# Transposing raw x and applying the first norm afterwards, in a hybrid gMLP, attention and PEER kernel

## What was changed

x is transposed as it lands. VectorE multiplies the transposed rows in PSUM by the norm's weights, which in this layout are one number a partition and block (`gain_cols`, now with the first norm's weights too). TensorE spreads the reciprocal root over the partitions by a product of ones and a diagonal, and VectorE multiplies the transposed rows by it; high and low part are then formed from SBUF. VectorE takes half of the sum of squares. The extension arrives as 128 rows of half the width, is transposed ahead of the first product, and its products begin after chunk 3, not chunk 2. The broadcast of the first weight row is gone; the other small loads of GpSimd start after the twelfth split. TensorE multiplies constants 4 times before the first transpose and 3 times before the first product.

```diff
-EXT_AFTER = 2
+EXT_AFTER = 3
+LOADS_AFTER = 12
+WARM = (4, 3)
@@ sync
             sp.dma_start(x[:], a["x_win"]).then_inc(x_in[0], DONE)
-            sp.dma_start(gain[:], a["mix0"].partition_broadcast(P)).then_inc(gain0_in, DONE)
             sp.dma_start(ident[:], a["ident"]).then_inc(ident_in, DONE)
+            sp.dma_start(gain_cols[:], a["gain_cols"]).then_inc(gain_cols_in, DONE)
+            sp.dma_start(x_ext[:], a["x_ext"]).then_inc(x_in[1], DONE)
             for n in range(CHUNKS):
-                if n == 1:
-                    sp.dma_start(x_ext[0:EXT, :], a["x_ext"]).then_inc(x_in[1], DONE)
@@ gpsimd
+            pool.wait_ge(hi_done, LOADS_AFTER)
-            for to, name in ((iota, "iota"), (mask, "mask"), (sink, "sink"),
-                             (gain_cols, "gain_cols"), (q_bias, "q_bias")):
+            for to, name in ((iota, "iota"), (mask, "mask"), (sink, "sink"), (q_bias, "q_bias")):
                 pool.dma_start(to[:], a[name]).then_inc(const_in, DONE)
...
-            load_gain("ffn0", 2 * HALVES)
+            pool.dma_start(gain[:], a["ffn0"].partition_broadcast(P)).then_inc(gain_in, DONE)
@@ scalar
-            norm_stats(N_WIN)
+            act.wait_ge(x_in[0], DONE)
+            nc.scalar.activation(h[:, half_cut(0)], x[:, half_cut(0)], ACT.Square,
+                                 accum_out=ssq[:, N_WIN, 0:1]).then_inc(ssq_done, 1)
             norm_root(N_WIN, 1)
+            act.wait_ge(x_in[1], DONE)
+            nc.scalar.activation(h_ext[:], x_ext[:], ACT.Square, accum_out=ext_ssq[:]).then_inc(ext_ssq_done, 1)
             split_hi(0)
-            for half in range(HALVES):
-                evict_hT_hi(half)
+            evict_hT_hi(0)
             split_hi(1)
-            norm_stats(N_EXT)
-            norm_root(N_EXT, 2)
+            act.wait_ge(ext_sum_mm, 1)
+            nc.scalar.activation(ext_rstd[:], ps[:, 7, 0:EXT], ACT.Sqrt, scale=1.0 / D,
+                                 bias=eps[:]).then_inc(std_done, 1)
             nc.scalar.preload_act_table(ACT.Gelu)
-            for n in range(2, AHEAD):
-                split_hi(n)
+            split_hi(2)
+            evict_hT_hi(1)
+            split_hi(3)
@@ vector
+            def xT_gain(half):
+                dve.wait_ge(tr_done, half + 1)
+                blocks = slice(half * HALF_BLOCKS, (half + 1) * HALF_BLOCKS)
+                seq.add(nc.vector.tensor_tensor(
+                    xT[:, blocks, :], ps[:, half, :].rearrange("p (c t) -> p c t", t=P),
+                    gain_cols[:, 0, blocks].unsqueeze(2).broadcast_to([P, HALF_BLOCKS, P]), ALU.mult))
+
+            def scale_xT(half):
+                blocks = slice(half * HALF_BLOCKS, (half + 1) * HALF_BLOCKS)
+                nc.vector.tensor_tensor(
+                    xT[:, blocks, :], xT[:, blocks, :],
+                    ps[:, 3, 0:P].unsqueeze(1).broadcast_to([P, HALF_BLOCKS, P]), ALU.mult).then_inc(xT_done, 1)
...
-            norm_rstd(N_WIN, 1)
-            dve.wait_ge(gain0_in, DONE)
-            normalise(N_WIN, rows_in(N_WIN), h_done)
+            nc.vector.tensor_tensor_reduce(h[:, half_cut(1)], x[:, half_cut(1)], x[:, half_cut(1)], 1.0, 0.0, ALU.mult,
+                                           ALU.add, ssq[:, N_WIN, 1:2]).then_inc(ssq_done, 1)
...
+            xT_gain(0)
+            norm_rstd(N_WIN, 0)
+            rstd_on_diagonal(N_WIN)
+            dve.wait_ge(ext_ssq_done, 1)
+            nc.vector.tensor_scalar(diag[:, 0, :], ident[:], ext_ssq[:], None, ALU.mult).then_inc(ext_diag_done, 1)
+            xT_gain(1)
+            dve.wait_ge(bcast_mm, 1)
+            seq.wait()
+            scale_xT(0)
             split_lo(0)
-            for half in range(HALVES):
-                evict_hT_lo(half)
+            evict_hT_lo(0)
             split_lo(1)
-            norm_rstd(N_EXT, 2)
-            normalise(N_EXT, rows_in(N_EXT), h_done)
-            for n in range(2, AHEAD):
-                split_lo(n)
+            scale_xT(1)
+            split_lo(2)
+            evict_hT_lo(1)
+            dve.wait_ge(std_done, N_EXT + 1)
+            nc.vector.reciprocal(ext_rstd[:], ext_rstd[:]).then_inc(rstd_done, 1)
+            split_lo(3)
+            dve.wait_ge(rstd_done, N_EXT + 1)
+            for c in range(DC):
+                at_col = c % HALF_BLOCKS * P + c // HALF_BLOCKS * EXT
+                ins = nc.vector.scalar_tensor_tensor(hT_ext[:, c, :], ps[:, 2, at_col:at_col + EXT], gain_cols[:, 0, c:c + 1],
+                                                     ext_rstd[:], ALU.mult, ALU.mult)
+            ins.then_inc(hT_ext_done, 1)
@@ tensor
+            def keep_busy(times):
+                for _ in range(times):
+                    nc.tensor.matmul(ps[:, 6, 0:QUARTER], ones[:].broadcast_to([P, P]), ones[:].broadcast_to([P, QUARTER]),
+                                     start=True, stop=True, skip_group_check=True)
+
+            pe.wait_ge(consts_set, 2)
+            keep_busy(WARM[0])
             pe.wait_ge(ident_in, DONE)
-            transposes(h, h_done, 0)
-            pe.wait_ge(hT_lo_done, HALVES)
+            pe.wait_ge(x_in[0], DONE)
+            for c in range(DC):
+                half, at_col = c // HALF_BLOCKS, c % HALF_BLOCKS * P
+                mm = nc.tensor.transpose(ps[:, half, at_col:at_col + P], x[:, c * P:(c + 1) * P], ident[:])
+                if at_col == HALF - P:
+                    mm.then_inc(tr_done, 1)
+            pe.wait_ge(x_in[1], DONE)
+            for c in range(HALF_BLOCKS):
+                mm = nc.tensor.transpose(ps[:, 2, c * P:(c + 1) * P], x_ext[:, c * P:(c + 1) * P], ident[:])
+            mm.then_inc(tr_done, 1)
+            pe.wait_ge(diag_rstd_done, 1)
+            nc.tensor.matmul(ps[:, 3, 0:P], ones[:].broadcast_to([P, P]), rstd_diag[:], start=True, stop=True,
+                             skip_group_check=True).then_inc(bcast_mm, 1)
+            pe.wait_ge(ext_diag_done, 1)
+            for j in range(2):
+                mm = nc.tensor.matmul(ps[:, 7, 0:EXT], ones[:].broadcast_to([P, P]), diag[:, 0, j * EXT:(j + 1) * EXT],
+                                      start=j == 0, stop=j == 1, skip_group_check=True)
+            mm.then_inc(ext_sum_mm, 1)
+            keep_busy(WARM[1])
             for g in range(V_GROUPS):
...
+                    if n < PER_GROUP and n % 2 == 0:
+                        pe.wait_ge(hT_lo_done, n // 2 + 1)
                     win_products(n, q, bank)
                     if n < EXT_AFTER:
                         continue
                     if n == EXT_AFTER:
-                        pe.wait_ge(h_done, 2 * HALVES)
-                        for c in range(DC):
-                            mm = nc.tensor.transpose(ps[:, 2, c * EXT:(c + 1) * EXT], h_ext[0:EXT, c * P:(c + 1) * P],
-                                                     ident[0:EXT, 0:EXT])
-                        mm.then_inc(tr_done, 1)
                         pe.wait_ge(hT_ext_done, 1)
```

More of the change, by code:

```diff
@@ L117 @@
 BIAS_MASK_AT = 8
-CONSTS = 5
+CONSTS = 4
 ATT_ROWS = 5
@@ L189, in build @@
         rstd_diag = take("rstd_diag", [P, P])
-        gain_cols = take("gain_cols", [P, 3, DC])
+        gain_cols = take("gain_cols", [P, 4, DC])
         q_bias = take("q_bias", [P, 2, 2 * PEER_HEADS])
@@ L263, in build @@
                                     ("v_ext", [P, V_HALF], F32))
-        x_ext, h_ext, bias_rows = within(e0, e0 + 12 * KB, ("x_ext", [P, D], F32), ("h_ext", [P, D], F32),
-                                         ("bias_rows", [2 * BIAS_ROWS, HALF], F32))
+        x_ext, h_ext, bias_rows, xT, ext_rstd, ext_ssq = within(
+            e0, e0 + 12 * KB, ("x_ext", [P, HALF], F32), ("h_ext", [P, HALF], F32),
+            ("bias_rows", [2 * BIAS_ROWS, HALF], F32), ("xT", [P, DC, P], F32),
+            ("ext_rstd", [P, EXT], F32), ("ext_ssq", [P, 1], F32))
         kv_sb, kT, aq_sb, aqT, probs, probsT, attT, xq, xg = within(
@@ L284, in build @@
         x_in = [sem("x_in_win"), sem("x_in_ext")]
-        (ident_in, token_sum_in, gain0_in, gain_in, bias_rows_in, const_in, ws_rows_in, ws_in, keys_in, last_u_in,
+        gain_cols_in, xT_done, ext_ssq_done, ext_diag_done, ext_sum_mm, bcast_mm = (
+            sem(n) for n in ("gain_cols_in", "xT_done", "ext_ssq_done", "ext_diag_done", "ext_sum_mm", "bcast_mm"))
+        (ident_in, token_sum_in, gain_in, bias_rows_in, const_in, ws_rows_in, ws_in, keys_in, last_u_in,
          att_bias_in, att_rows_in, y_out) = (
             sem(n) for n in (
-            "ident_in", "token_sum_in", "gain0_in", "gain_in", "bias_rows_in", "const_in", "ws_rows_in", "ws_in",
+            "ident_in", "token_sum_in", "gain_in", "bias_rows_in", "const_in", "ws_rows_in", "ws_in",
             "keys_in", "last_u_in", "att_bias_in", "att_rows_in", "y_out"))
@@ L326, in slot_place @@
             return n % UV, n // UV + 1
-        res = {N_WIN: x, N_EXT: x_ext, N_FFN0: x, N_MIX1: x}
-        rows_of = {N_EXT: slice(0, EXT)}
-        every = slice(0, P)
```

(94 more changed lines are left out.)

## The program it belongs to

```python
def rmsnorm(x, g):
    return x * lax.rsqrt(jnp.mean(x * x, axis=-1, keepdims=True) + EPS) * g

h = rmsnorm(x, norm_mix_g[0])                       # D = 1024
z = gelu(h @ w_in + b_in)                           # w_in: 1024 x 6144
u, v = split(z)                                     # 3072 columns each
v = layernorm(v, ln_g, ln_b)
x = x + (u * (W_s @ v + b_s)) @ w_out + b_out       # W_s: chunk-causal, 128 positions
x = x + peer_ffn(rmsnorm(x, norm_ffn_g[0]))         # 128 gathered experts a token
...                                                 # layer 1: attention, peer_ffn; final rmsnorm
```

## Where the time went without the edit

| what | value |
|---|---|
| time, three runs | 753.8 us median (753.24 to 773.94) |
| profiled execution | 752.77 us, its span 751.0 us |
| spans of the 8 cores | 744.1 to 751.0 us |
| TensorE busy | 526.3 us (70%) |
| VectorE busy | 466.7 us (62%) |
| ScalarE busy | 187.2 us (25%) |
| GpSimd busy | 189.5 us (25%) |
| DMA | 243.67 MB, mean 324 GB/s over the span |

### Profiler output for the unedited kernel

The page is one execution under the profiler, slowest core; times in us unless marked ns, Lnnn a source line. Parts: engine busy times, 40 slices in busy tenths (PEclk is TensorE's granted clock), DMA queues, the critical chain, the costliest instruction groups (busy, mean ns, idle before and its releaser), DMA issues.

```text
span 751.0 us, 6341 instructions; the slowest of 8 cores (744.1 to 751.0 us)
## 1 busy us (share of the span) xinstructions
PE 526.3 (70%) x2104; PEld 257.8 (34%) x2104; DVE 466.7 (62%) x1026; ACT 187.2 (25%) x391; POOL 189.5 (25%) x195
## 2 busy tenths in 40 slices
PE   2899999998388986866766766666666777433333
PEld 1555576776144442422222222222222343200000
DVE  2466588995675765856757658567555521875554
ACT  3454497672112121020200200201000221202001
POOL 2100000002523333333333333323332000634420
PEclk9999999999799999999999999999999997655555
DMA  9999799999999999999999999999999999999995
GB/s 253 275 340 334 221 310 316 290 318 344 342 338 338 343 341 332 337 328 343 341 343 332 339 335 344 344 333 335 339 342 342 319 337 334 302 340 343 339 343 209
DMA packets 44177, 243.67 MB, mean 324 GB/s; under 512 B 5168, under 2 KB 5600, under 8 KB 23664
## 3 DMA queue, kind: packets, MB, share of 16 engines
q0 software_dynamic: 25392, 176.54, 69.8%
q1 hardware_dynamic: 18752, 66.72, 27.5%
HBM read 243.12 MB, written 0.13 MB: 324 GB/s over the span
## 4 chain that ended last, share of the span: by engine, by line
DMA 59%; PE 26%; DVE 8%; issue 4%; ACT 2%; SPq 1%; POOL 0%; DVEq 0%; ACTq 0%
DMA uv<-experts,expert 53%; DMA raw<-stream 6%; PE ps L1190 6%; PE ps L1034 4%; PE ps L1035 3%; PE ps L1036 3%; PE ps L1065 3%; DVE w_lo L676 2%; PE ps L1101 1%; DVE diag L855 1%; SPq L367 1%; DVE uv L838 1%; PE ps L1041 1%; PE ps L1352 1%; PE ps L1196 1%
## 5 line engine op out<-in xcount | busy, mean ns | idle before, releaser
L1190 PE MATMUL ps<-uv,diag 128*128 128x512 f32 x512 | 258.8, 629 | 124.8 <-DVE diag L855 124.5
L838 DVE CUSTOM_DVE_ANT_0 uv<-uv,h_sb 128x1024 f32<-128x1024 f32 x160 | 196.1, 1226 | 148.8 <-DMA uv<-experts,expert 148.4
L405 POOL DMA_INDIRECT uv<-experts,expert x158 | 170.7, 1080 | 364.2 <-PE ps L1190 241.4
L1190 PEld LDWEIGHTS ps<-uv,diag 128*128 128x128 f32 x512 | 89.7, 193 | 277.5 <-DVE diag L855 212.1
L512 ACT ACTIVATE act_v<-dot 128x1 f32<-128x1 f32 x160 | 32.4, 203 | 420.6 <-DVE dot L838 420.1
L676 DVE TENSOR_TENSOR w_lo<-raw,w_hi 128x1024 fp32r<-128x1024 f32 x72 | 85.8, 1220 | 43.4 <-ACT w_hi L454 42.7
L454 ACT ACTIVATE w_hi<-raw 128x1024 fp32r<-128x1024 f32 x72 | 75.7, 1059 | 59.1 <-DMA raw<-stream 19.3
L1196 PE MATMUL ps<-uv,diag 128*32 128x256 f32 x256 | 34.6, 633 | 61.7 <-DVE diag L855 61.7
L855 DVE TENSOR_SCALAR diag<-ident,act_v,gate 128x128 f32<-128x128 f32 x128 | 50.4, 394 | 22.1 <-ACT act_v L512 21.9
L1034 PE MATMUL ps<-w_hi,hT_hi 128*128 128x512 f32 x96 | 42.0, 437 | 6.3 <-DVE hT_lo L703 4.3
L1035 PE MATMUL ps<-w_lo,hT_hi 128*128 128x512 f32 x96 | 38.9, 406 | 0.0
(11 more groups left out here) (216 smaller groups left out, 465.4 us busy)
## 6 DMA issues: line engine op xcount, KB each, us to landing
raw<-stream SPq DMA_DIRECT2D x124, 512.0 KB, 17.3
gb<-ln_gb POOLq DMA_DIRECT2D x8, 384.0 KB, 10.1
uv<-experts,expert POOLq DMA_INDIRECT x158, 23.2
keys<-keys POOLq DMA_DIRECT2D x2, 1024.0 KB, 17.3
ws_rows<-ws_rows POOLq DMA_DIRECT2D x1, 768.0 KB, 16.5
x_sb<-x_win SPq DMA_DIRECT2D x1, 512.0 KB, 3.5
gain<-mix SPq DMA_DIRECT2D x1, 512.0 KB, 6.7
ws<-ws POOLq DMA_DIRECT2D x1, 512.0 KB, 11.5
```

What stands on the lines that cost most here:

```text
L405: pool.indirect_dma_start(uv[:, n % UV, :], None, a[f"experts{layer}"], bass.IndirectOffsetOnAxis(expert[:, s:s + 1], 0)).then_inc(uv_in[n ...
L838: nc.vector.tensor_tensor_reduce(uv[:, r, 0:D], uv[:, r, 0:D], h[:], 1.0, 0.0, ALU.mult, ALU.add, dot[:, s:s + 1]).then_inc(dot_done, 1)
L1190: mm = nc.tensor.matmul(ps[:, ACC + half, :], diag[:, at_diag, :], uv[:, r, D + half * HALF:D + (half + 1) * HALF], start=s == 0, stop=last)
```

## Timing with the edit

Change in run time: -0.9%.

The changed kernel takes 746.4 us (median of 10 runs) against 753.2 us for the kernel before (median of 10 runs beside it). The ratio is 0.991, 95% interval 0.9896 to 0.9924: 6.8 us less, 5.7 to 7.8. The profiled execution has spans of 738.8 to 744.1 us on its cores; its page is that of core 1.

The account below looks back on a forecast made before the run. The start was taken as bound by what TensorE is handed, later stages by DMA. Work 7 to 8 us earlier, capped near 7 by 5.3 us idle DMA, 1.5 us broadcast and some tenths, was taken as 6.3: 747.5 us, range 743 to 751.

Parts of the forecast that it names:

- The front: Kernel start: first product near 12.3 us, third chunk waiting until about 16, work ending at 29.8 ends near 22.
- The constant products: TensorE at the start: they fill idle time and cost nothing beyond a few tenths.
- The downstream cap: DMA after the front: 5.3 us idle between 75 and 105 plus 1.5 us for the broadcast caps gain near 7.
- the path to the first products: Kernel start: norm waits for the broadcast weight row until 8.03, transposes for the identity until 9.36, first product at 15.59.
- a risk of 9 us: Second weight stage: about 3.2 MB of postponed loads leave the ring short, could cost 9 us without the gain: 762 us.
- The forecast of 7 to 8 us: Kernel start: the work that ended at 29.8 us ends near 22, 7 to 8 us earlier.
- The shortage that the postponed loads were feared to cause in the second stage: Second weight stage: loads after the twelfth split fall into the stream's prefetch and leave the ring short when most needed.

## Afterwards

### Why the prediction was right, and in which step it was not

The prediction was 747.5 us, 743 to 751, within 2%. Measured were 746.4 us against 753.2, a ratio of 0.991 (0.9896 to 0.9924).

The main cause, as measured: TensorE's first weight stage gets going 7.3 us earlier (first product of the fifth chunk at 24.6 us instead of 31.9, medians of the cores), the first expert gather starts 7.4 us earlier (176.5 instead of 183.9), and DMA, whose busy share is 0.98 or more from there to 650 us and 0.9 or more to the end, has less left to move at any given time.

What made the start earlier has two parts, and neither gives the whole. With the kernel before left as it was and only its loads rearranged (the identity first, GpSimd's small loads after the twelfth split) the fifth chunk started 2.6 us earlier and the kernel took 2.4 us less. With the whole change except that postponement it started 3.4 us earlier and took 2.9 us less. Together they gave 7.3 and 6.8. The second part holds the new norm, the new order for the extension and the dropped broadcast of 0.52 MB, which by its bytes alone is worth 1.5 us; no run took these apart.

The end is set by DMA, and this accounts for the size. Adding GB/s times length over stretches from 0 to 176 us gives 53.7 MB moved before and 55.4 after (means of the cores). The changed kernel also needs 0.52 MB less in all. It owes 187.7 MB at that point where 190.0 were owed, and 2.26 MB at the gather stage's 338 GB/s are 6.7 us; 6.8 were measured. The same sum for the variants:

| kernel | owed at 176 us, MB | sum, us | measured, us (interval) |
|---|---|---|---|
| before | 190.0 | 0 | 0 |
| changed | 187.7 | -6.7 | -6.8 (-7.8 to -5.7) |
| changed, small loads at the start | 188.9 | -3.1 | -2.9 (-4.1 to -1.7) |
| before, only the loads rearranged | 189.3 | -2.0 | -2.4 (-3.6 to -1.1) |
| changed, no constant products | 187.9 | -6.3 | -6.0 (-7.6 to -4.5) |
| changed, 2.1 MB more, plain | 189.6 | -1.2 | -0.5 (-1.7 to +0.7) |
| changed, 2.1 MB more, broadcasts | 189.9 | -0.1 | +2.1 (-0.4 to +4.6) |
| before, 2.1 MB more, broadcasts | 193.0 | +9.0 | +6.5 (+4.4 to +8.4) |

(Means of cores 0 to 5 for the two variants of the kernel before.) The last row lies just outside its interval, the others hold. The runs with extra bytes are what shows that DMA sets the end: they left the first gather where it was and still lengthened the kernel, by 6.3 us for 2.1 MB in plain loads.

Of the rate the Trainium skill says, in "Perfetto Trace Analysis", section "Roofline", that a trn2 core's share of memory bandwidth is 358 GB/s when both cores of a pair use it. The gather stage's 338 GB/s, with all 8 cores at work, lies 6% below, so the trace agrees with that figure as a limit. By its busy share of 0.99, too, little is left to win there by keeping DMA busier.

Point by point:

- The front. The forecast was a first product near 12.3 us, a third chunk held until about 16 by VectorE's passes over the second half, and work 7 to 8 us earlier. Measured were 12.78 and 16.90 on core 3, the core whose rows the forecast used (12.6 for the first product over all cores), and the work was 8.7 us earlier on that core and 7.3 over all. The times held over all cores; the path given for them did not, as said below.
- The constant products, forecast to "cost nothing beyond a few tenths". They do not cost; without them the fifth chunk starts 0.7 us later and the kernel took 746.7 us, a difference from 746.4 that the runs do not resolve.
- The downstream cap. The forecast was 5.3 us of idle DMA time taken up and 1.5 us for the dropped broadcast, about 7 together. The idle time between 75 and 105 us fell from 4.7 to 0.2 us (medians), and 0.52 MB fewer are worth 1.5 us by the sum above. The size held, and so did the picture that an earlier start pays by the idle DMA time it fills. Read the other way round, that idle time gives room for free bytes, it did not hold: 2.1 MB more in the kernel before, as broadcasts and where it had that idle time, cost 6.5 us and not 1. Why they were not absorbed is settled only in part: between 60 and 75 us the cores moved some 260 to 290 GB/s instead of 320 to 345, at nearly the same busy share. Plain bytes were not tried in that kernel.
- The step that missed is the path to the first products. The forecast had the broadcast weight row hold the norm and the identity hold the transposes, and through them the first product. But in the kernel before, the transposes had ended (at 11.3 us on core 3, the page's core) when ScalarE was still waiting for chunk 0 of the weights, whose split stands ahead of the eviction of the transposed rows:

```profile
12.02 1.06 ACT L454 ACTIVATE w_hi<-raw 128x1024 fp32r<-128x1024 f32 x1 [5.83 <-DMA raw<-stream]
...
16.18 1.06 ACT L454 ACTIVATE w_hi<-raw 128x1024 fp32r<-128x1024 f32 x1 [2.13 <-DMA raw<-stream]
...
22.58 1.06 ACT L454 ACTIVATE w_hi<-raw 128x1024 fp32r<-128x1024 f32 x1 [1.23 <-DMA raw<-stream]
22.66 0.50 PE L1034 MATMUL ps<-w_hi,hT_hi 128*128 128x512 f32 x1 [1.98 <-DVE w_lo L676]
```

On every core the split of chunk 0 began only when the chunk landed, and the first product followed it by 3.57 us before the change and by 2.97 after; the transposes had ended 0.6 to 2.6 us before that split did. The split began at 11.5 us before and 9.7 after (medians), so 1.8 of the 2.4 us by which the first product is earlier came from the landing of the chunk, and 0.6 from the shorter work behind it. The norm with its transposes had 0.6 to 2.6 us to spare; it was the next limit and not the first.

- From the same step, the postponed small loads were taken only as a risk of 9 us. They are no risk here, and carry 2.4 to 3.9 us of the gain. With those loads put back to the start the changed kernel gave up 3.9 of its 6.8 us, because ScalarE waited 9.8 us for the stream's chunks instead of 4.8 on one core. In the old kernel their postponement, with the identity first, gave 2.4 us by itself. The profile before had the sign of it in the lines above: the second and fourth chunk, too, were split only when they had landed. The forecast of 7 to 8 us came out in part by luck: it assumed without saying so that the chunks would be there in time, and the same change had cleared their way.
- The shortage that the postponed loads were feared to cause in the second stage did not come: TensorE was busy for all of 75 to 120 us with the loads late.

Loads of one engine slowed those of another. In the changed kernel a chunk of the stream took 13.9 to 18.1 us from issue to landing (the core's median over the first 30 us), and with GpSimd's small loads in flight beside it 17.0 to 25.0, later by 3 us or more on every core. The Trainium skill has a rule for it, in "DMA: Bandwidth & Descriptors", section "Queues, rings and completion order": each DMA engine takes turns between the queues that have work. The traces agree as far as they show it: in those 30 us the engines spent 67% of their time on the stream's queue and 25% on GpSimd's (core 3).

### What to carry to other kernels

Where DMA is full from some point to the end, ask of any earlier change how many bytes it lets the chip move before that point and how many it drops; here a shift on the compute engines was worth just that, and 2.1 MB of plain loads cost 6.3 us although no engine waited for them. At the start of a kernel whose first products wait for a stream, a load that they don't need can still be on their path, whatever queue it is issued from: look at when each of the first chunks lands, and not only at the first wait of TensorE. Follow the wait back through every engine: here TensorE waited for VectorE, VectorE for ScalarE, and ScalarE for chunk 0. And before crediting the larger edit, run its cheap half alone: here moving loads gave 2.4 us with nothing computed differently.

### What the runs showed of the hardware

- TensorE's first products can be slow while the granted clock reads full. In the kernel before the row of 15 to 20 us gives a granted clock of 1.00, the level of 2.4 GHz, but 512-column products took 0.63 us until about 19.6 us and 0.39 after, on the same core. Ahead of them TensorE had done eight transposes and then idled for 4.3 us. After 2.0 more us of idle time the granted clock from 23 to 25 us was 0.51, the level of 1.2 GHz, and from 23.4 us on the products took 0.63 us again, the same as under the reading of 1.00.
- Added broadcasts were not free although there was idle DMA time shortly after them: 6.5 us (4.4 to 8.4) for 2.1 MB of broadcasts, with 4.7 us of idle time at hand.
- A busy share of 1.00 does not mean a fixed rate: over stretches of 15 us with a share of 0.99 to 1.01 a core moved between 266 and 359 GB/s.
